# Router logits from unscaled tokens, and the order of the experts' first weight loads

## The chip, the cores and the metric

The kernel runs on one core of one Trainium2 chip. The metric is the device time of one execution in microseconds (us). The median of three runs of the kernel before is 3573.34 us (3571.9 to 3573.92).

## The reference, cut to what matters

The model is two blocks over 512 tokens of width D = 1024, all in float32. The change lies in the end of the second block, between the mixer's output projection and the mixture of experts:

```
x  = x + merged @ w_out
h2 = x * rsqrt(mean(x * x, -1) + 1e-6) * ffn_norm_g          # rmsnorm_2
g_logits = h2 @ w_rg + b_rg                                  # 4 groups
e_logits = h2 @ w_re + b_re                                  # 32 experts
grp      = argmax(g_logits);  the two best of the group's 8 experts, gates from softmaxes
y[token] += gate * (silu(h2 @ w_gate[e]) * (h2 @ w_up[e])) @ w_down[e]   # d_expert 512
out = rmsnorm_2(x + y, final_norm_g)
```

Each expert has three matrices of 2 MB; 32 experts are 201 MB, and every one of them is loaded once.

## The kernel before, in words

Tokens stand in SBUF twice, as `xT` (x) and `hT` (normed x), channels on the partitions: 8 tiles of 128 channels (`KT`), 512 columns of tokens in two halves of 256 (`m.halves`, `TH`), each half being two groups of 128 (`HT`; `TT` = 4 in all). The second mixer runs half by half; the change touches its second half's last part, `second_merge`, which is three calls of `project` (a 1024x1024 product of 8 output tiles; weights in four slots, prefetched by SP as slots come free). Every `project` and every stage is a block, at whose end all engines meet; an instruction of a later block waits for the slowest engine of the block ahead.

`SplitNorm` spreads the norm ahead of the experts over these calls. Behind the second `project`, `sums_of_first` lets SP issue four small router loads and then the first two expert loads (`near.load`: gate and up matrices of pair 0), while TensorE sums the first half's squares (ones as weights). In the third `project` (w_out, line L351 with `up_a`), VectorE adds each tile to x (L2849), and applies the norm to a tile of the first half (L470). Behind it, `rest_of_second` does the same for the second half in a chain: squares (ScalarE), sum (TensorE, L452), mean, root, reciprocal, product (VectorE, L470), then logits with the router as weights (TensorE, L515; 36 weight columns, 256 tokens moving), and a copy (ScalarE, L523).

`route` is the first block of the last stage. TensorE turns the logits and then hT to rows (tokens on partitions); ScalarE copies the rows and stores them to DRAM as `h_kept` (L3597, its own queue q10). VectorE picks groups and experts, and places tokens: each expert has 64 slots, two experts are a pair of 128 rows, 16 pairs. It ends with `mo_columns`, the list of tokens of every pair. SP meanwhile loads gate and up of pair 1 into the far two of four ring slots (`load_pair`, L3133, queue q1; 4 MB each); the second of the two waits until all of `h_kept` is stored. GpSimd waits for `mo_columns` and `h_kept`, then gathers the rows of pairs 0 and 1 (L3149, queue q0).

`run_experts` is the next block. Per pair: TensorE turns the gathered rows (L3162), multiplies gate and up (L3176, 16 products of two records each per matrix), turns the hidden rows (L3188) and multiplies down (L3201). SP refills a ring slot when its matrix has been used: down of pair 0 goes where gate of pair 0 was, and so waits for `g_made`; gate of pair 2 waits for `u_made`; and so on through 48 loads, the last down matrices in four parts. `combine` adds the rows up at the end.

Of the kernel before, what the change touches and what calls it, by code (L numbers as in the profile page):

```python
# [5 lines left out]
P = 128  # L6
# [427 lines left out]
class SplitNorm:  # L434


    def __init__(self, m, own, scale, router, near):
        self.m, self.scale, self.near = m, scale, near
        self.rstd = own.enter_context(m.nc.sbuf_tensor("end_rstd", [P, T], F32, side="right"))
        self.router, self.bias, self.load_router, self.router_landed = router  # L440
        self.logits = self.rstd[0:NG + NE, :]
        self.logits_summed = m.sem("logits_summed")
        self.squared, self.summed, self.rooted, self.normed = (m.sem(f"end_{x}") for x in ("squared", "summed", "rooted", "normed"))

    def square(self, act, half, t):
        act.activation(half.h[:, t, :], half.x[:, t, :], ACT.Square).then_inc(self.squared, 1)

    def sum_up(self, pe, half, kept0):
        pe.wait_ge(self.m.tile_kept, kept0 + 1)
        for t in range(KT):  # L450
            pe.wait_ge(self.squared, KT * half.j + t + 1)
            ins = pe.matmul(self.m.ps[0][:, 0:TH], self.m.ones[:, :], half.h[:, t, :], start=(t == 0), stop=(t == KT - 1))  # L452
        ins.then_inc(self.summed, 1)

    def root(self, act, half):
        r = self.rstd[:, half.tokens]
        act.wait_ge(self.rooted, 2 * half.j + 1)
        act.activation(r, r, ACT.Sqrt).then_inc(self.rooted, 1)

    def mean(self, dve, half):  # L460
        dve.wait_ge(self.summed, half.j + 1)
        dve.tensor_scalar(self.rstd[:, half.tokens], self.m.ps[0][:, 0:TH], 1.0 / D, EPS, ALU.mult, ALU.add).then_inc(self.rooted, 1)

    def invert(self, dve, half):
        r = self.rstd[:, half.tokens]
        dve.wait_ge(self.rooted, 2 * half.j + 2)
        self.m.dve.link(dve, dve.reciprocal(r, r))

    def apply(self, dve, half, t):
        dve.scalar_tensor_tensor(out=half.h[:, t, :], in0=half.x[:, t, :], scalar=self.scale[:, t:t + 1],  # L470
                                 in1=self.rstd[:, half.tokens], op0=ALU.mult, op1=ALU.mult).then_inc(self.normed, 1)

    def sums_of_first(self, block, made0, kept0):
        first = self.m.halves[0]

        @block.sync
        def _(sp):
            self.load_router(sp)
            self.near.load(sp)

        @block.scalar
        def _(act):
            for t in range(KT):
                self.square(act, first, t)

        @block.tensor
        def _(pe):
            self.sum_up(pe, first, kept0)

        @block.vector  # L490
        def _(dve):
            self.mean(dve, first)

    def squares_of_second(self, block, made0, kept0):
        first, second = self.m.halves

        @block.scalar
        def _(act):
            self.root(act, first)
            for t in range(KT):  # L500
                act.wait_ge(self.m.tile_kept, kept0 + t + 1)
                self.square(act, second, t)

    def rest_of_second(self, block, made0, kept0):
        second = self.m.halves[1]

        @block.tensor
        def _(pe):
            self.sum_up(pe, second, kept0)
            self.router_landed(pe)  # L510
            pe.wait_ge(self.m.tile_kept, kept0 + KT)
            for half in self.m.halves:
                for t in range(KT):
                    pe.wait_ge(self.normed, KT * half.j + t + 1)
                    ins = pe.matmul(self.m.ps[1][0:NG + NE, half.tokens], self.router[:, t, :], half.h[:, t, :],  # L515
                                    start=(t == 0), stop=(t == KT - 1))
            ins.then_inc(self.logits_summed, 1)

        @block.scalar
        def _(act):  # L520
            self.root(act, second)
            act.wait_ge(self.logits_summed, 1)
            self.m.act.mark(act.copy(self.logits, self.m.ps[1][0:NG + NE, 0:T]))  # L523

        @block.vector
        def _(dve):
            self.mean(dve, second)
            self.invert(dve, second)
            for t in range(KT):
                self.apply(dve, second, t)  # L530
# [2276 lines left out]
def second_merge(m, half, y, projected, up_a, w_up_ssd, w_out, scale_y, scaled, end=None):  # L2807

    nc = m.nc
    with ExitStack() as own:  # L2810
# [6 lines left out]
        def load_gates(block, made0, kept0):  # L2817
            @block.scalar
            def _(act):
                for j in range(4):  # L2820
                    act.dma_start(gates[:, 4 * j:4 * j + 4, :],
                                  projected[4 * j:4 * j + 4].rearrange("k p t -> p k t")).then_inc(landed, 16)
                act.wait_ge(landed, 64)
# [11 lines left out]
        def ready(pe, b, k):  # L2835
            if b == 0:
                pe.wait_ge(scaled, k + 1)
            if b == 4 and k == 0:
# [7 lines left out]
                after=end and end.sums_of_first)  # L2846
# [3 lines left out]
        if end:  # L2850
            first = m.halves[0]
            project(m, w_out[0], KT, lambda k: up_a[:, k, :], KT, keep, other=end.squares_of_second,
                    setup=lambda dve: end.invert(dve, first), hook=lambda dve, t: end.apply(dve, first, t), after=end.rest_of_second)
# [17 lines left out]
def load_router(m, own, w_rg, b_rg, w_re, b_re):  # L2871
# [9 lines left out]
    def load(sp):  # L2881
        for dst, src in parts:
            sp.dma_start(dst, src).then_inc(landed, 16)
# [3 lines left out]
def route(m, turned_logits, bias, gate, dest, extra_expert, columns, meanwhile, store_rows, first_rows_in, h_rows, x_rows):  # L2887
# [4 lines left out]
    nc = m.nc  # L2892
    with ExitStack() as tmp:
# [44 lines left out]
        logits_made, ex_made, counted, ready = (m.sem(f"mo_{x}") for x in ("logits", "exps", "counted", "iotas"))  # L2938
        h_turned, x_turned, rows_kept = (m.sem(f"mo_{x}") for x in ("h_turned", "x_turned", "rows_kept"))
        spread, listed, columns_made = (m.sem(f"mo_{x}") for x in ("spread", "listed", "columns_made"))  # L2940
        with nc.Block() as block:
# [6 lines left out]
            def _(pool):  # L2948
# [3 lines left out]
                iota(down4[:, :], [[-1, NG]], NG, 0)  # L2952
# [14 lines left out]
            def _(pe):  # L2967
# [9 lines left out]
                for t in range(TT):  # L2977
                    ins = pe.transpose(m.ps[0][:, t * 64:t * 64 + NG + NE], turned_logits[:, t * P:(t + 1) * P],
                                       m.ident[0:NG + NE, 0:NG + NE])
                ins.then_inc(logits_made, 1)  # L2980
# [15 lines left out]
            def _(act):  # L2996
                def keep(dst, done, banks, store=None):
                    for n in range(2 * TT):
                        act.wait_ge(done, n + 1)
                        act.copy(dst[:, n // 2, (n % 2) * 512:(n % 2 + 1) * 512], banks[n % len(banks)][:, :]).then_inc(rows_kept, 1)  # L3000
                        if store and n % 2:
                            store(act, n // 2, rows_kept)

                act.wait_ge(ex_made, 1)
                act.activation(ex[:, :, :], ex[:, :, :], ACT.Exp).then_inc(ex_made, 1)
                keep(h_rows, h_turned, m.ps[4:8], store_rows)
                act.wait_ge(ex_made, 3)
                act.activation(e2[:, :, :], e2[:, :, :], ACT.Exp).then_inc(ex_made, 1)
                keep(x_rows, x_turned, m.ps[4:8])

            @block.vector
            def _(dve):
# [3 lines left out]
                dve.wait_ge(ready, 1)  # L3016
                dve.wait_ge(logits_made, 1)
# [768 lines left out]
```

## Time and profile before

| | us |
|---|---|
| median of three runs | 3573.34 |
| profiled execution, device time | 3574.43 |
| its span, first to last instruction | 3572.7 |
| PE busy in the span | 2700.8 (76%) |
| DMA traffic | 1006.32 MB, mean 282 GB/s |

The span is what the trace shows; the device time lies 1.73 us above it. A time in the rows counts from the span's start. PE is TensorE's matmuls, PEld its weight loads, DVE VectorE, ACT ScalarE, POOL GpSimd, SP the engine that issues most DMAs. An ending q (SPq) marks what an engine's sequencer does. One float32 product shows as two records.

### The profile page before, as it was taken

Reading aid. Unit: us, or ns where it says so; the run is one execution under the profiler, and the core shown is the slowest. Engines: PE = TensorE matmul, PEld = TensorE weight load, DVE = VectorE, ACT = ScalarE, POOL = GpSimd, SP = SyncE. Lnnn points to the kernel's source line nnn. Section 1 sums busy time; section 2 is a strip of 40 time slices with the busy share of each in tenths; the row PEclk is TensorE's granted clock in tenths of the full one; section 3 lists DMA queues with packets and bytes.
Section 4 is the critical chain, followed back from the end, with each engine's and each line's share of the span. In section 5 each row is a group of like instructions: output and inputs, shape, how many; then the busy total and the mean of one; then the engine's idle time right before and its main releaser. Section 6 shows DMA issues by size and latency. Waiting matters only on the chain. (4 is left out here: it accounts for less than half of the span.)

```text
span 3572.7 us, 44757 instructions
## 1 busy us (share of the span) xinstructions
PE 2700.8 (76%) x17746; PEld 1947.3 (55%) x17746; DVE 2109.8 (59%) x4097; ACT 595.0 (17%) x1235; POOL 1307.6 (37%) x1086
## 2 busy tenths in 40 slices
PE   6877463579960286999966576989999888787787
PEld 5766453464420174888844364778887667222232
DVE  6547989877759879989987886242222544000001
ACT  1121003100000012222212200132222321000001
POOL 0001476767767676777655666000000000000000
PEclk8988786789985597999977788989999889899898
DMA  8516798989999897999987799313332335899997
GB/s 330 190 59 212 259 338 283 324 325 363 389 376 371 324 372 251 385 376 393 392 314 275 271 388 352 101 60 97 99 104 75 107 118 214 347 428 428 428 428 320
DMA packets 390751, 1006.32 MB, mean 282 GB/s; under 512 B 30381, under 2 KB 234515, under 8 KB 375699
## 3 DMA queue, kind: packets, MB, share of 16 engines
q0 software_dynamic: 150912, 549.52, 41.0%
q1 hardware_dynamic: 211856, 406.65, 31.0%
q10 hardware_dynamic: 27779, 47.38, 3.7%
q8 instruction: 134, 2.20, 0.3%
q14 instruction: 70, 0.57, 0.0%
HBM read 971.99 MB, written 31.46 MB: 281 GB/s over the span
## 5 line engine op out<-in xcount | busy, mean ns | idle before, releaser
L1538 POOL DMA_INDIRECT ring<-in_peer_u_dram,index x512 | 683.7, 1335 | 381.2 <-DVE ring L1616 202.1
L1538 POOL DMA_INDIRECT ring<-in_peer_v_dram,index x512 | 594.2, 1161 | 293.1 <-issue 134.0
L351 PE MATMUL bank<-hT,weights 128*128 128x256 f32 x1984 | 455.1, 393 | 116.3 <-ACTq L142 55.4
L351 PEld LDWEIGHTS bank<-hT,weights 128*128 128x128 f32 x1984 | 392.1, 198 | 178.8 <-issue 108.6
L1933 PE MATMUL bank<-hT,weights 128*128 128x256 f32 x1792 | 417.9, 387 | 3.9 <-DVE weights L2131 3.9
L1933 PEld LDWEIGHTS bank<-hT,weights 128*128 128x128 f32 x1792 | 334.4, 191 | 53.3 <-DVE weights L2131 4.3
L1616 DVE SCALAR_TENSOR_TENSOR ring<-ring,h_rows_a 128x1024 f32<-128x1024 f32 x256 | 304.8, 1221 | 71.9 <-DMA ring<-in_peer_u_dram,index 69.9
L1622 DVE SCALAR_TENSOR_TENSOR h_rows_b<-ring,coef,h_rows_b 128x1024 f32<-128x1024 f32 x238 | 305.2, 1282 | 46.7 <-DMA ring<-in_peer_v_dram,index 26.6
L1616 DVE SCALAR_TENSOR_TENSOR ring<-ring,h_rows_b 128x1024 f32<-128x1024 f32 x256 | 299.9, 1223 | 7.1 <-DMA ring<-in_peer_u_dram,index 6.6
L2950 POOL IOTA mo_down<- 128x4 f32 x1 | 0.1, 145 | 792.5 <-POOLq L160 792.5
L1635 PE MATMUL bank<-ring,weights 128*128 128x512 f32 x512 | 221.9, 596 | 4.3 <-DVE weights L1610 4.3
L3252 DVE COPY weights<-bank 128x512 f32<-128x512 f32 x16 | 11.1, 692 | 292.1 <-PE bank L3188 292.1
L1622 DVE SCALAR_TENSOR_TENSOR h_rows_a<-ring,coef,h_rows_a 128x1024 f32<-128x1024 f32 x127 | 163.1, 1284 | 13.3
L1635 PEld LDWEIGHTS bank<-ring,weights 128*128 128x128 f32 x512 | 97.8, 191 | 127.7 <-issue 127.7
L3149 POOL DMA_INDIRECT weights<-h_kept,mo_columns x16 | 15.0, 938 | 397.8 <-PE bank L3162 379.8
L3176 PE MATMUL bank<-xp_near,weights 128*64 128x512 f32 x512 | 131.7, 674 | 36.3 <-DMA xp_near<-in_w_exp_gate_dram 23.5
L3176 PE MATMUL bank<-xp_far,weights 128*64 128x512 f32 x512 | 123.8, 640 | 34.8 <-DMA xp_far<-in_w_exp_gate_dram 22.6
L1778 PE MATMUL bank<-ident,h_rows_a 128*128 128x128 f32 x16 | 3.7, 424 | 189.0 <-SPq L132 189.0
L2269 DVE TENSOR_TENSOR rc_Y<-rc_Y,bank 128x512 f32<-128x512 f32 x40 | 27.3, 683 | 193.2 <-PE bank L2236 193.2
L351 PE MATMUL bank<-ssd_y,weights 128*128 128x256 f32 x512 | 117.8, 394 | 11.5 <-ACTq L142 8.8
L351 PEld LDWEIGHTS bank<-ssd_y,weights 128*128 128x128 f32 x512 | 101.1, 199 | 28.8 <-issue 13.7
L3176 PEld LDWEIGHTS bank<-xp_near,weights 128*64 128x64 f32 x512 | 42.2, 154 | 121.0 <-issue 95.4
(584 smaller groups left out, 4192.0 us busy)
## 6 DMA issues: line engine op xcount, KB each, us to landing
weights<-in_w_in_dram SPq DMA_DIRECT2D x112, 512.0 KB, 4.0
weights<-in_w_in_dram SPq DMA_DIRECT2D x54, 1024.0 KB, 10.6
xp_near<-in_w_exp_gate_dram SPq DMA_DIRECT2D x9, 4096.0 KB, 34.4
xp_far<-in_w_exp_up_dram SPq DMA_DIRECT2D x9, 4096.0 KB, 33.6
xp_near<-in_w_exp_up_dram SPq DMA_DIRECT2D x7, 4096.0 KB, 33.1
xp_far<-in_w_exp_gate_dram SPq DMA_DIRECT2D x7, 4096.0 KB, 35.6
xp_near<-in_w_exp_down_dram SPq DMA_DIRECT2D x7, 4096.0 KB, 34.5
xp_far<-in_w_exp_down_dram SPq DMA_DIRECT2D x7, 4096.0 KB, 34.5
```

The lines of the kernel that those rows point to most:

```text
L351: ins = pe.matmul(m.ps[b][:, 0:TH], m.weights[:, s, k, c * P:(c + 1) * P], rhs(k), start=(k == 0), stop=(k == k_tiles - 1))
L1538: pool.indirect_dma_start(out=self.ring[:, n % RING, :], out_offset=None, in_=self.tables[table], in_offset=bass.IndirectOffsetOnAxis(ap=s ...
L1616: dve.scalar_tensor_tensor(out=slot, in0=slot, scalar=1.0, in1=row, op0=ALU.mult, op1=ALU.mult, accum_out=dots[:, j:j + 1]).then_inc(self. ...
L1622: dve.scalar_tensor_tensor(out=row, in0=slot, scalar=coef[:, j:j + 1], in1=row, op0=ALU.mult, op1=ALU.add).then_inc(self.free, 1)
L1635: ins = pe.matmul(bank[:, :], diag[:, j % self.DIAGS, :], self.ring[:, n % RING, h * 512:(h + 1) * 512], start=(j in (0, PICKS)), stop=(j ...
L1778: ins = pe.transpose(m.ps[k][:, t * P:(t + 1) * P], rows[:, t, k * P:(k + 1) * P], m.ident[:, :])
L1933: ins = pe.matmul(self.m.ps[3 + pair % 2][:, c * TH:(c + 1) * TH], self.weights[:, (i + 2) % self.SLOTS, k % (KT // 2), c * P:(c + 1) * P] ...
L2269: dve.tensor_tensor(dst[:, :, :], dst[:, :, :], bank3(5 + j), ALU.add).then_inc(xy_kept, 1)
L2950: iota = lambda ap, pat, b, cm: c.link(pool, pool.iota(ap, pat, base=b, channel_multiplier=cm, allow_small_or_imprecise_dtypes=True))
L3149: pool.indirect_dma_start(out=self.xr[:, p % 2, :], out_offset=None, in_=self.h_rows, in_offset=bass.IndirectOffsetOnAxis(ap=columns[:, p: ...
L3176: ins = pe.matmul(m.ps[2 + j][q, :], self.xT[:, k, q], self.ring[slots[j]][:, h, k * DE:(k + 1) * DE], start=(k == 0), stop=(k == KT - 1))
L3252: dve.tensor_copy(self.hidT[:, :, :].rearrange("p k r -> p (k r)"), self.m.ps[4][:, :]).then_inc(self.h_kept, 1)
```

## The change

The logits are now computed from x itself: the router's weights are multiplied once by the norm's gain (`scale_router`, VectorE), tokens become the weights of TensorE and the 36 router columns move, so that logits come out with tokens on the partitions, and the row factor 1/rms (`end_inv`) is applied when the bias is added. hT holds x times gain only (`weigh`, ScalarE, both halves during the w_out product); the factor is applied where ScalarE copies the turned rows. Squares are added tile by tile on VectorE (`add_square`), and TensorE sums them with one column of ones. The router's loads go from SP, behind the second product, to ScalarE's queue in the first product. In `route`, VectorE no longer waits for GpSimd's ten constants at its start, only later for them, and both Exp move behind the stores. Loads: up of pair 1 leaves `route` and is issued in `run_experts` behind both gathers' landing; down of pair 0 is loaded in two halves, the first released when half of pair 0's gate product has used the first half of its slot (`halfway`); TensorE waits for that first half ahead of its loop over the pairs.

```diff
+    def multiply(self, pe, half):
+        for i in range(HT):
+            t0 = half.j * HT + i
+            for t in range(KT):
+                ins = pe.matmul(self.logits[:, t0, :], half.x[:, t, i * P:(i + 1) * P], self.router[:, t, :],
+                                start=(t == 0), stop=(t == KT - 1))
...
+    def sum_up(self, pe, half):
+        pe.wait_ge(self.added, (KT - 1) * (half.j + 1))
+        for i in range(HT):
+            t0 = half.j * HT + i
+            ins = pe.matmul(self.sums[half.j][:, i:i + 1], self.squares[:, t0 * P:(t0 + 1) * P], self.m.ones[:, 0:1],
+                            start=True, stop=True)
...
     def rest_of_second(self, block, made0, kept0):
...
         def _(pe):
-            self.sum_up(pe, second, kept0)
-            self.router_landed(pe)
             pe.wait_ge(self.m.tile_kept, kept0 + KT)
-            for half in self.m.halves:
-                for t in range(KT):
-                    pe.wait_ge(self.normed, KT * half.j + t + 1)
...
+            self.multiply(pe, second)
+            self.sum_up(pe, second)
...
+                end.root(act, second)
+                for n in range(2 * TT):
+                    act.wait_ge(h_turned, n + 1)
+                    if n == 0:
+                        act.wait_ge(inverted, 1)
...
+                    if n % 2:
+                        store_rows(act, n // 2, rows_kept)
...
+            for s in range(2):
+                sp.wait_ge(x.x_landed[s], 16)
+            x.load_pair(sp, 1, 1, 3)
+            sp.wait_ge(halfway, 1)
+            x.load_part(sp, 2, 0, 4, 0, half_landed)
             sp.wait_ge(x.g_made, 1)
-            x.load_pair(sp, 2, 0, 4)
+            x.load_part(sp, 2, 0, 4, 1, x.w_landed[0])
...
+            x.up(pe, 0, (0, 1), (16, 16), halfway=halfway)
             x.turn_x(pe, 1, 1, 0)
+            pe.wait_ge(half_landed, 16)
```

SP's program before, and then now, behind the second product of `second_merge` (mo_w and mo_b are the router, xp_near the first two ring slots):

```order
L287 DMA weights<-in_w_out_dram 128x8x256 x4
L476 UNCONDITIONAL_BRANCH
L2883 DMA mo_w<-in_w_router_group_dram 128x8x4
L2883 DMA mo_b<-in_b_router_group_dram 128x4
L2883 DMA mo_w<-in_w_router_expert_dram 128x8x32
L2883 DMA mo_b<-in_b_router_expert_dram 128x32
L3269 DMA xp_near<-in_w_exp_gate_dram 128x2x4096
L3269 DMA xp_near<-in_w_exp_up_dram 128x2x4096
```

```order
L287 DMA weights<-in_w_out_dram 128x8x256 x4
L503 UNCONDITIONAL_BRANCH
L3309 DMA xp_near<-in_w_exp_gate_dram 128x2x4096
L3309 DMA xp_near<-in_w_exp_up_dram 128x2x4096
L160 UNCONDITIONAL_BRANCH
```

The four router loads have left SP, so that the two expert loads follow the w_out weights directly.

SP's program before, and then now, from `route` into `run_experts` (L2941 and L2969 are the end of `route`; xp_far is the other two slots):

```order
L3133 DMA xp_far<-in_w_exp_gate_dram 128x2x4096
L3133 DMA xp_far<-in_w_exp_up_dram 128x2x4096
L2941 UNCONDITIONAL_BRANCH
L3347 UNCONDITIONAL_BRANCH
L3290 TENSOR_LOAD mo_extra_expert
L3290 ISA x2
L3133 DMA xp_near<-in_w_exp_down_dram 128x2x4096
L3133 DMA xp_near<-in_w_exp_gate_dram 128x2x4096
```

```order
L3165 DMA xp_far<-in_w_exp_gate_dram 128x2x4096
L2969 UNCONDITIONAL_BRANCH
L3388 UNCONDITIONAL_BRANCH
L3331 TENSOR_LOAD mo_extra_expert
L3331 ISA x2
L3165 DMA xp_far<-in_w_exp_up_dram 128x2x4096
L3178 DMA xp_near<-in_w_exp_down_dram 128x2x2048 x2
L3165 DMA xp_near<-in_w_exp_gate_dram 128x2x4096
```

Up of pair 1 now stands behind the engines' meeting and the register load, ahead of down of pair 0, which is two issues.

TensorE's program before and now, around the w_out product (L351 with up_a):

```order
L452 MATMUL bank<-hT,ones 128x256 x8
L160 UNCONDITIONAL_BRANCH
L338 UNCONDITIONAL_BRANCH
L351 MATMUL bank<-up_a,weights 128x256 x64
L507 UNCONDITIONAL_BRANCH
L452 MATMUL bank<-hT,ones 128x256 x8
L515 MATMUL bank<-hT,mo_w 36x256 x16
```

```order
L466 MATMUL bank<-mo_w,xT 128x36 x16
L473 MATMUL bank<-ones,end_squares 128x1 x2
L160 UNCONDITIONAL_BRANCH
L338 UNCONDITIONAL_BRANCH
L351 MATMUL bank<-up_a,weights 128x256 x64
L550 UNCONDITIONAL_BRANCH
L466 MATMUL bank<-mo_w,xT 128x36 x16
L473 MATMUL bank<-ones,end_squares 128x1 x2
```

Ahead of the product and behind it there are now 16 products of 36 columns and two of one column, where there were 8 of 256 columns, and 24.

## Rows read from the trace of the kernel before

**Rows 1.** Busy times, granted clock and DMA by stretch.

```profile
core 0: us, PE busy (x) PEld busy (x) DVE busy (x) ACT busy (x) POOL busy (x), PEclk, DMA share, GB/s
155.00:165.00 10.00, 9.96 (x63) 9.99 (x64) 6.87 (x14) 5.72 (x6) 0.00 (x0) 0.69 0.32 105
...
3016.80:3036.10 19.30, 14.72 (x90) 12.68 (x90) 14.17 (x77) 10.19 (x19) 1.77 (x10) 0.82 0.85 327
3051.40:3064.90 13.50, 11.45 (x42) 4.93 (x44) 0.69 (x1) 1.89 (x3) 0.94 (x1) 0.68 0.13 39
3160.00:3500.00 340.00, 270.62 (x1176) 99.83 (x1172) 22.79 (x33) 25.33 (x43) 8.43 (x9) 0.93 1.01 428
3055.40:3060.00 4.60, 4.58 (x12) 1.64 (x14) 0.00 (x0) 0.26 (x1) 0.40 (x1) 0.50 0.38 114
3060.00:3065.00 5.00, 5.00 (x24) 1.71 (x22) 0.00 (x0) 0.12 (x1) 0.00 (x0) 0.98 0.00 0
```

**Rows 2.** SP's DMA issues in order of time: start, duration, line, destination<-source.

```profile
2968.99 0.58 SPq L2883 DMA_DIRECT2D mo_w<-in_w_router_group_dram  x1
...
2973.97 0.47 SPq L3269 DMA_DIRECT2D xp_near<-in_w_exp_up_dram  x1
3016.83 0.37 SPq L3133 DMA_DIRECT2D xp_far<-in_w_exp_gate_dram  x1
3036.14 0.37 SPq L3133 DMA_DIRECT2D xp_far<-in_w_exp_up_dram  x1
3064.88 0.37 SPq L3133 DMA_DIRECT2D xp_near<-in_w_exp_down_dram  x1
3071.74 0.37 SPq L3133 DMA_DIRECT2D xp_near<-in_w_exp_gate_dram  x1
3080.99 0.37 SPq L3133 DMA_DIRECT2D xp_far<-in_w_exp_up_dram  x1
```

**Rows 3.** Issue to landing in us (last number), issues of 3036 to 3040.

```profile
xp_far<-in_w_exp_up_dram SPq DMA_DIRECT2D x1, 4096.0 KB, 14.2
weights<-h_kept,mo_columns POOLq DMA_INDIRECT x2, 12.8
```

**Rows 4.** The same for issues of 3051 to 3065.

```profile
xp_near<-in_w_exp_down_dram SPq DMA_DIRECT2D x1, 4096.0 KB, 12.8
weights<-h_kept,mo_columns POOLq DMA_INDIRECT x1, 4.5
```

**Rows 5.** Timeline around the w_out product and the end of the mixer's stage.

```profile
2968.38 3.62 PE L452 MATMUL bank<-hT,ones 128*128 128x256 f32 x16
...
2974.89 29.52 PE L351 MATMUL bank<-up_a,weights 128*128 128x256 f32 x128 [2.89 <-PEq L160]
...
3004.45 0.42 DVE L2849 TENSOR_TENSOR xT<-bank,xT 128x256 f32<-128x256 f32 x1 [2.64 <-PE bank L351]
...
3007.79 7.10 PE L515 MATMUL bank<-hT,mo_w 128*36 128x256 f32 x32
...
3014.93 0.58 ACT L523 COPY end_rstd<-bank 36x512 f32<-36x512 f32 x1 [6.15 <-PE bank L515]
```

**Rows 6.** Timeline, TensorE: records of 128 weight columns and few moving columns.

```profile
155.04 10.33 PE L573 MATMUL bank<-ones,ring 128*128 128x1 f32 x64 [0.84 <-PEq L160]
...
336.00 4.69 PE L1183 MATMUL bank<-keysT,qT 128*128 128x128 f32 x40
```

**Rows 7.** Line L1183 alone: ns min/median/max of one record.

```profile
L1183 PEld LDWEIGHTS bank<-keysT,qT x64: 186/192/192, 291.5 to 340.3; 128*128 128x128 f32 x64
L1183 PE MATMUL bank<-keysT,qT x64: 272/275/335, 291.7 to 340.4; 128*128 128x128 f32 x64
```

**Rows 8.** Timeline of `route` and the first pair: routing's start and end, gathers, TensorE.

```profile
3019.27 0.31 DVE L3019 TENSOR_TENSOR mo_logit<-bank,mo_b 128x144 f32<-128x144 f32 x1 [5.42 <-POOL weights L2961]
...
3035.85 0.16 DVE L3091 CAST mo_columns<-bank 128x24 uint32<-128x24 f32 x1
...
3036.88 0.96 POOL L3149 DMA_INDIRECT weights<-h_kept,mo_columns  x1 [17.65 <-DMA h_kept<-weights]
...
3038.15 0.94 POOL L3149 DMA_INDIRECT weights<-h_kept,mo_columns  x1 [0.30 <-issue]
3052.62 1.97 PE L3162 MATMUL bank<-ident,weights 128*128 128x128 f32 x8 [16.85 <-PEq L2941]
...
3055.42 16.29 PE L3176 MATMUL bank<-xp_near,weights 128*64 128x512 f32 x64 [0.83 <-issue]
```

**Rows 9.** Line L2941, end of `route`: ns, start.

```profile
L2941 POOLq DRAIN  x1: 14305/14305/14305, 3037.1 to 3037.1; - x1
```

More of the change, by code:

```diff
@@ L442, in __init__ @@
[L442 to L449, printed above, removed]
-        for t in range(KT):
-            pe.wait_ge(self.squared, KT * half.j + t + 1)
-            ins = pe.matmul(self.m.ps[0][:, 0:TH], self.m.ones[:, :], half.h[:, t, :], start=(t == 0), stop=(t == KT - 1))
+        self.logits = m.ps[0][:, 256:512].rearrange("p (t n) -> p t n", n=64)[:, :, 0:NG + NE]
@@ L453, in sum_up, with average @@
+    def sum_up(self, pe, half):
[4 more added lines that the diff above has]
+                            start=True, stop=True)
         ins.then_inc(self.summed, 1)
+    def average(self, dve, half):
+        q = slice(half.j * HT, (half.j + 1) * HT)
+        dve.wait_ge(self.summed, half.j + 1)
+        dve.tensor_scalar(self.mean[:, q], self.sums[half.j], 1.0 / D, EPS, ALU.mult, ALU.add).then_inc(self.averaged, 1)
@@ L473, in sums_of_first, with weigh, first_hook @@
+    def weigh(self, act, half, t):
+        return act.activation(half.h[:, t, :], half.x[:, t, :], ACT.Identity, scale=self.scale[:, t:t + 1])
+    def first_hook(self, dve, t):
+        if t < KT // 2:
+            for u in (2 * t, 2 * t + 1):
+                self.add_square(dve, self.m.halves[0], self.m.halves[0].h, u)
     def sums_of_first(self, block, made0, kept0):
@@ L2850, in second_merge @@
         if end:
[L2851 to L2853 removed]
+            first, sq = m.halves[0], gates[:, 0:KT, :]
+            project(m, w_out[0], KT, lambda k: up_a[:, k, :], KT, keep, other=end.squares_of_second(sq),
+                    setup=lambda dve: end.average(dve, first), hook=lambda dve, t: end.second_hook(dve, t, sq),
+                    after=end.rest_of_second, ready=end.bank_free)
         else:
@@ L2879, in load_router, with load, route @@
     landed = m.sem("router_landed")
-    def load(sp):
+    def load(eng):
         for dst, src in parts:
-            sp.dma_start(dst, src).then_inc(landed, 16)
+            eng.dma_start(dst, src).then_inc(landed, 16)
     return w, b, load, lambda eng: eng.wait_ge(landed, 16 * len(parts))
-def route(m, turned_logits, bias, gate, dest, extra_expert, columns, meanwhile, store_rows, first_rows_in, h_rows, x_rows):
-    nc = m.nc
+def route(m, end, gate, dest, extra_expert, columns, meanwhile, store_rows, first_rows_in, h_rows, x_rows):
+    nc, second = m.nc, m.halves[1]
     with ExitStack() as tmp:
@@ L3566, in _, with second_experts @@
                 scale(TT - 1, tiles[-1])
-def second_experts(m, router, near, w_gate, w_up, w_down, final_norm_g, h_kept, y_rows, out):
+def second_experts(m, end, near, w_gate, w_up, w_down, final_norm_g, h_kept, y_rows, out):
     nc = m.nc
@@ L3603, in first_rows_in @@
                     work[0].gather_x(pool, p, columns)
-            route(m, *router, gate, dest, extra_expert, columns, meanwhile, store_rows, first_rows_in, h_rows, rows)
+            route(m, end, gate, dest, extra_expert, columns, meanwhile, store_rows, first_rows_in, h_rows, rows)
             run_experts(m, *work, columns, extra_expert, y_rows)
```

167 lines of the change are left out of this document (90 added, 77 removed).

## The prediction

> **What bounds the kernel now.** I read the busy shares by stretch first. From 3160 to 3500 us the DMA share is 1.01 at 428 GB/s [rows 1]: the experts run at the pace of their weight stream, and TensorE (270.62 of 340 us busy) waits for it. The end of the kernel is therefore the moment at which the stream runs without a break, plus what is then still to be loaded at 428 GB/s. So the question is when that moment comes, and with how many loads behind it. SP's issues in order of time answer it [rows 2]: four of 48 loads are out by 3036.14, the fifth, down of pair 0, goes out at 3064.88, and between 3051.4 and 3064.9 the wire carries 39 GB/s, one gather [rows 1]. From 3064.88 on 44 loads remain and the stream does not break again. That issue waits for TensorE's first gate product, which starts at 3055.42; before it stand the turn of the gathered rows at 3052.62, the end of `route`, and the gathers, issued at 3036.88 and 3038.15 [rows 8]. GpSimd's drain at the end of `route` lasts 14.3 us from 3037.13, to 3051.43 [rows 9]: the block ends only when both gathers have landed. The gathers took 12.8 us in the middle [rows 3], because up of pair 1 was issued 0.7 us ahead of them and filled the wire; the third gather, on an empty wire, took 4.5 [rows 4].
>
> **The change, term by term.** The sum is made against the profiled execution, whose device time is 3574.43 us; the median of the runs shown is 1.09 us below it.
>
> *The block ahead of w_out.* What ends it before is SP: router issues from 2968.99, the second expert load issued at 2973.97 and out at 2974.44, then the w_out product at 2974.89 [rows 2, 5], 0.45 us later. With the router loads moved to ScalarE's queue, two products earlier, behind four loads there and ahead of nothing but a wait, SP is through near 2970, and TensorE ends the block instead: 16 products are 32 records, the two sums 4 more, 36 in all. No row has 36 moving columns. The nearest has 128 weight columns and 128 moving: 40 records in 4.69 us, 0.117 each [rows 6]. The row with one moving column gives 10.33/64 = 0.161, at a mean granted clock of 0.69 [rows 1, 6]; at the full one that would be 0.111. I take 0.117, as 36 columns lie between one and 128: 36 x 0.117 = 4.2 us from 2968.38, so w_out starts at 2972.6 + 0.45 = 2973.05, **1.85 us earlier**. Dearer records cost 72 times their excess, both places counted: 3.2 us at 0.161.
>
> The Trainium skill ("TensorE: Matmul & The Clock Gate", § LDWEIGHTS) has a weight load's time follow its columns, P/1.2 ns. That speaks against the swap of roles, 128 columns for 36. By it the 72 records would be 72 x 0.107 = 7.7 us, an estimate, against 8.4 here, and the sum 0.7 us better.
>
> *The end of the mixer's stage.* Before, the last tile is kept at 3004.87 and ScalarE's copy of the logits ends at 3015.51: 10.64 us of sum, mean, root, reciprocal, eight VectorE products and TensorE's 7.10 us [rows 5]. Now TensorE's 36 records follow the kept tile, 4.2 us and about 0.1 of drain; the square and the add of the last tile (two operations of 0.42, as L2849) lie beside them. **6.3 us** go. The next stage starts 1.32 us behind as before (3015.51 to 3016.83, [rows 2, 5]): at 3008.7 instead of 3016.83, 8.15 earlier together. VectorE's adds and ScalarE's `weigh` in the three products are one to three operations of 0.42 us per tile of 3.7 us (29.52/8, [rows 5]): hidden; without that cover they would cost up to 1 us a tile.
>
> *Routing.* The gathers wait for the last of `mo_columns`, written at 3036.01, and the landing of `h_kept`; the trace names the second [rows 8]. Routing's first instruction stood 2.44 us into the stage (3016.83 to 3019.27, [rows 2, 8]), as VectorE waited for GpSimd's constants; mean, root, reciprocal and four products, seven or eight small operations, take about 1 us of that now, so routing and rows gain up to 1.5. But from 3016.80 to 3036.10 the wire carries 327 GB/s, that is 6.3 MB: gate of pair 1 and the stores, 4.19 + 2.10 MB. An earlier issue of the stores does not shrink that, so I price it at **0**, with those 1.5 us as the upper bound. The Exp moved behind the stores are off this path. Gather issue: 3036.88 - 8.15 = 3028.7.
>
> *The gathers alone.* The second is issued 1.27 later and lands 4.5 after, plus 0.3 for sharing the wire with the first: 3034.8. The lower bound of the gain is the old 12.8 [rows 3, 4]. From the drain's end to TensorE's first turn were 1.19 us, which SP needs too: up of pair 1 is issued, and TensorE turns, at 3036.1. Before, that was 3052.62: **16.5 us earlier**, of which 8.15 from above and about 8.3 from the empty wire.
>
> *The stream.* Up of pair 1 is now in it: 4.194 MB at 428 GB/s are 9.8 us, and the third gather, no longer in a gap, 0.52 MB or 1.2. Down of pair 0 can start on the wire at 3036.1 + 11.0 = 3047.1, where before it was issued, on an idle wire too, at 3064.88. **Gain 17.8 us**, if its issue is not late.
>
> *The halves.* Half of the gate product is 16 of 32 records. In 3055.4 to 3060 the granted clock is 0.50 (1.2 GHz) and 12 records pass, then 24 in 5.0 us at 0.98 [rows 1]: 5.5 us for the first half, 8.3 behind the turn's start. First half issued at 3044.4, before 3047.1. The second at 3036.1 + 12.26 = 3048.4 (3064.88 - 3052.62), before 3047.1 + 4.9 = 3052.0. Gate of pair 2 needs 19.1 (3071.74): 3055.2, before 3056.9. Up of pair 2 needs 28.4 (3080.99): 3064.5, before 3066.7. TensorE's wait for the first half would end near 3055 (3.0 us from wire to landing: 12.8 against 9.8), and TensorE comes to it at 3056. So nothing breaks, with 1 to 3.6 us to spare; a whole load, issued at 3048.4, would have come 1.3 us late, which is what the halves save.
>
> The Trainium skill ("DMA: Bandwidth & Descriptors", § Anatomy of one DMA) gives each transfer a fixed 2.0 us beside bytes/436e3. By that rule two halves pay 2.0 us more than one load, and the sum would be 3557.5; but loads that queue up pass at 428 GB/s here, without such a gap.
>
> Sum: 3574.43 - 17.8 = 3556.6 for the profiled execution, 3555.5 for the median.
>
> **Rivals.** (a) *Weights don't overlap with products.* If in the new 36-record stretches each weight load (0.192) and its product (0.275) came one behind the other [rows 7], a record would cost 0.467: 72 x 0.35 = 25.2 us more, and the time 3580.7, slower. The balance tips at 0.364 a record. Against it: the same rows in sequence pass in 0.117. 3%. (b) *The gathers stay slow*, because scattered rows, not the wire, set 12.8: 8.3 us less gain, 3563.8. Against it stands the third gather's 4.5, alone on the wire, though it is one only; for it, that two go together. 9%. (c) *The stream breaks again* in pairs 1 and 2: TensorE starts cold, or the wait for the first half delays it, and a refill is issued late; margins are 1 to 3.6 us, so 2 to 6 us of idle wire: 3557.5 to 3561.5. 13%. (d) *Records at 0.161*: 3558.7. 8%. (e) *Each half pays its fixed part*: an isolated load's 3.0 us beside the wire time [rows 4], once more: 3558.5. Against it: 428 GB/s over 340 us [rows 1]. 3%. (f) *Stores get through earlier*, to the bound: 3554.0. 8%. (g) *The change does not do what it says*, near 0: SP's first loads were never what ended the block, or the gap comes back elsewhere: 2%.
>
> **How the numbers follow.** My forecast has the remaining 54%, and with (f) its own range is 3552 to 3558. The range 3551 to 3564 adds (b), (c), (d) and (e) and leaves out what lies beyond: (a), (g) and two of these together, under 2 in 10. A change of 0.2%, 7.1 us, is about what a measurement of this kernel can tell from none. All cases but (a) and (g) gain over 7.1 by themselves; (b) together with (c) or (d) does not, 3%: faster 0.92, same 0.05, slower 0.03.
>
> **What the changed profile would show.** The w_out product starts near 2973.05; the next stage near 3008.7; 32 records of L466 in 3.7 us; the first gathers landing 4 to 6 us after issue with an empty wire; the drain of GpSimd near 5 us; up of pair 1 issued near 3036; no slice without traffic from 3037 on; halves issued near 3044 and 3048. A stretch of idle wire behind up of pair 1, a w_out start behind 2974.9, or gathers above 8 us would make the prediction wrong.

## The result, and the profile after

| | us |
|---|---|
| changed kernel, median of seven runs | 3569.94 (3559.38 to 3575.03) |
| kernel before, median of seven runs beside it | 3583.05 (3571.9 to 3593.12) |
| ratio, 95% interval | 0.996 (0.9942 to 0.9979) |
| changed kernel, profiled execution | 3572.44, span 3570.7 |

The change makes the kernel faster, by 14.3 us as the ratio has it (7.5 to 20.8). The forecast difference of 17.8 us lies in that interval; the forecast time, 3555.5 (3551 to 3564), does not hold 3569.94. The kernel before, too, came out 9.7 us above the median of its first three runs. So two questions are to be kept apart: how much the changed part saves, and what the rest of the kernel does to the level, the time of the whole. One execution among the runs below, of the load order alone, took 7531.67 us and stands in none of the numbers.

The profiled spans differ by 2.0 us only, yet the changed part is 18.6 us shorter. TensorE's timeline shows where it begins (columns: start, duration, engine, line, operation, and behind the count the idle time before it and what ended it):

```profile
2985.03 3.66 PE L466 MATMUL bank<-mo_w,xT 128*128 128x36 f32 x32
2988.51 0.58 PE L473 MATMUL bank<-ones,end_squares 128*128 128x1 f32 x4
2989.42 29.55 PE L351 MATMUL bank<-up_a,weights 128*128 128x256 f32 x128 [0.32 <-PEq L160]
...
3019.01 0.43 DVE L2875 TENSOR_TENSOR xT<-bank,xT 128x256 f32<-128x256 f32 x1 [2.70 <-PE bank L351]
```

The first router product starts at 2985.03, where the sum that it replaces started at 2968.38 [rows 5]: the code ahead, the same in both, ended 16.65 us later. From this product to the span's end are 3570.70 - 2985.03 = 585.67 us, against 3572.70 - 2968.38 = 604.32 before. I call this the stretch. SP's issues in order of time:

```profile
3024.98 0.37 SPq L3165 DMA_DIRECT2D xp_far<-in_w_exp_gate_dram  x1
3051.93 0.37 SPq L3165 DMA_DIRECT2D xp_far<-in_w_exp_up_dram  x1
3059.98 3.80 SPq L3178 DMA_DIRECT2D xp_near<-in_w_exp_down_dram  x2
3070.28 0.37 SPq L3165 DMA_DIRECT2D xp_near<-in_w_exp_gate_dram  x1
3079.53 0.37 SPq L3165 DMA_DIRECT2D xp_far<-in_w_exp_up_dram  x1
```

The two halves of down of pair 0 are one row: from 3059.98 to the second's end at 3063.78. In place of [rows 2], up of pair 1 now follows the gathers, and down of pair 0 follows it by 8.1 us instead of 28.7. The gathers on GpSimd's timeline, the two landings (median issue to landing, us) and the drain of GpSimd at the end of `route` (duration in ns):

```profile
3044.40 0.96 POOL L3187 DMA_INDIRECT weights<-h_kept,mo_columns  x1 [17.13 <-DMA h_kept<-weights]
3045.66 0.94 POOL L3187 DMA_INDIRECT weights<-h_kept,mo_columns  x1 [0.30 <-issue]
```

```profile
weights<-h_kept,mo_columns POOLq DMA_INDIRECT x2, 4.7
```

```profile
L2969 POOLq DRAIN  x1: 6174/6174/6174, 3044.6 to 3044.6; - x1
```

They took 12.8 [rows 3], and the drain 14.3 us [rows 9]. Busy times by stretch, with the columns of [rows 1]:

```profile
3044.40:3051.90 7.50, 0.00 (x0) 0.00 (x0) 0.09 (x2) 0.00 (x0) 1.89 (x2) 0.50 0.43 140
3057.40:3070.00 12.60, 12.60 (x60) 4.49 (x56) 0.00 (x0) 0.60 (x1) 0.00 (x0) 0.98 1.00 417
3070.00:3160.00 90.00, 78.54 (x360) 29.13 (x360) 7.59 (x11) 7.64 (x13) 3.73 (x4) 0.96 1.01 428
3160.00:3500.00 340.00, 271.96 (x1166) 99.93 (x1162) 22.78 (x33) 25.34 (x44) 8.39 (x9) 0.92 1.01 428
```

The gap of 39 GB/s ahead of down of pair 0 [rows 1] is gone: from 3057.4 on the wire is full and stays so. Left are the gathers' own stretch at 140 GB/s and the start of up of pair 1, issued at 3051.93, whose first packets pass 1.0 us later: 283 GB/s from 3051.9 to 3057.0.

### The profile page after: what moved, and what is told of

The parts are those of the page before. It is cut to its first block and busy times, and to the rows that moved or that the text cites. A ratio compares the mean times of both kernels' runs of the same rounds, so it can differ in the third digit from the quotient of the medians.

```text
span 3570.7 us, 44799 instructions
## 1 busy us (share of the span) xinstructions
PE 2701.2 (76%) x17750; PEld 1958.0 (55%) x17750; DVE 2105.5 (59%) x4099; ACT 600.6 (17%) x1250; POOL 1315.9 (37%) x1086
## 5 line engine op out<-in xcount | busy, mean ns | idle before, releaser
L1562 POOL DMA_INDIRECT ring<-in_peer_u_dram,index x512 | 692.9, 1353 | 381.1 <-DVE ring L1640 202.0
L351 PE MATMUL bank<-hT,weights 128*128 128x256 f32 x1984 | 460.8, 397 | 114.9 <-ACTq L142 55.4
L351 PEld LDWEIGHTS bank<-hT,weights 128*128 128x128 f32 x1984 | 396.9, 201 | 178.3 <-issue 109.2
L351 PE MATMUL bank<-ssd_y,weights 128*128 128x256 f32 x512 | 118.6, 396 | 11.8 <-ACTq L142 9.1
L351 PEld LDWEIGHTS bank<-ssd_y,weights 128*128 128x128 f32 x512 | 101.9, 200 | 29.1 <-issue 14.0
```

Source lines behind the costliest of these rows:

```text
L351: ins = pe.matmul(m.ps[b][:, 0:TH], m.weights[:, s, k, c * P:(c + 1) * P], rhs(k), start=(k == 0), stop=(k == k_tiles - 1))
L1562: pool.indirect_dma_start(out=self.ring[:, n % RING, :], out_offset=None, in_=self.tables[table], in_offset=bass.IndirectOffsetOnAxis(ap=s ...
```

## Experiments

In the runs below stretches are read as above; the time of a step counts from the first router product (or first sum).

**Does the level scatter, or does the change delay the code ahead?** Both kernels once more, unchanged, on one chip.

> The kernel before, unchanged, timed against itself and profiled a second time. In the first two profiles everything from the first router product on is 18.65 us shorter after the change (its start to the span's end: 3570.7 - 2985.03 = 585.67 us after, 3572.7 - 2968.38 = 604.32 before), but the code ahead of it, which the change does not touch, is 16.65 us later. Theory 1, the level scatters: the part ahead of 2968 is a matter of the single execution and the chip, so this second profile of before starts its first sum anywhere between 2965 and 2990, the 604.3 us behind it repeat to within 2 us, and single times spread over 10 us or more while the ratio holds 1.000 within 0.003. Theory 2, the change delays the code ahead of it: here the first sum starts within 3 us of 2968.4 again, and single times lie within 3 us of each other.

> The changed kernel again, profiled and timed beside the kernel before on one chip. Theory 1, the level scatters: the stretch from the first router product to the span's end repeats at 585.7 us within 2, its start falls where it falls, between 2965 and 2990, with no fixed distance to before, and the two medians differ by 18.6 us less or more the scatter of a median, 14 to 23. Theory 2, the change delays the code ahead: the router product starts 5 to 17 us later than the first sum of the kernel before on the same chip, and the medians differ by 2 to 13 us only.

Measured: before against itself 1.0007 (0.9993 to 1.0021), single times 3570.4 to 3592.0; the changed kernel 0.9939 (0.992 to 0.9959) of before, median 3558.14. The medians lie 20.6 us apart. The stretches were 602.47 and 585.61. TensorE's timeline of the second profile of before, then of the changed kernel:

```profile
2976.72 3.62 PE L452 MATMUL bank<-hT,ones 128*128 128x256 f32 x16
2983.36 27.87 PE L351 MATMUL bank<-up_a,weights 128*128 128x256 f32 x128 [3.02 <-PEq L160]
```

```profile
2970.27 3.66 PE L466 MATMUL bank<-mo_w,xT 128*128 128x36 f32 x32
2974.67 29.55 PE L351 MATMUL bank<-up_a,weights 128*128 128x256 f32 x128 [0.32 <-PEq L160]
```

Now it is before that starts later, 2976.72 against 2970.27. The changed code repeats within 0.1 us, the code ahead of it moves by 15 us with no sign of the change in it: theory 1. Where it moves is seen in the first block's experts, whose 1024 gathers of rows end with those of the second table (line, operation, ns min/median/max, first and last start). Before twice, then the changed kernel twice:

```profile
L1538 POOL DMA_INDIRECT ring<-in_peer_v_dram,index x512: 932/1083/2512, 800.2 to 2223.4; - x171
```

```profile
L1538 POOL DMA_INDIRECT ring<-in_peer_v_dram,index x512: 932/1084/2509, 800.0 to 2231.8; - x171
```

```profile
L1562 POOL DMA_INDIRECT ring<-in_peer_v_dram,index x512: 932/1083/2512, 804.0 to 2235.0; - x171
```

```profile
L1562 POOL DMA_INDIRECT ring<-in_peer_v_dram,index x512: 932/1084/2559, 804.1 to 2222.5; - x171
```

The first gather starts at 308 to 310 us in each, the last one between 2222.5 and 2235.0; from there to the first router product are 744.9 to 750.1 us. So most of the scatter arises in these 1914 to 1925 us, ahead of everything that the change touches. The change also touches the two products just ahead of the stretch (squares, router loads) and could have moved a cost there. It did not: in all fourteen profiles of this document, the last gather to the stretch takes 744.9 to 748.0 us with the old code (four) and 743.7 to 750.1 with the new (ten), and the product next to the stretch takes 27.86 or 27.87 us in every one. Nor is the scatter one of chips alone: on each of three chips single times of the kernel before spread over 19 to 26 us, about medians of 3578.7, 3584.8 and 3585.6.

**Which part gives how much?** One kernel has up of pair 1 back in `route`, ahead of the gathers, one the load order alone, one the norm part alone, without halves.

```diff
-            for s in range(2):
-                sp.wait_ge(x.x_landed[s], 16)
-            x.load_pair(sp, 1, 1, 3)
...
-                work[0].load_pair(sp, 0, 1, 2)
+                for j in range(2):
+                    if j:
+                        sp.wait_ge(h_stored, 16 * TT)
+                    work[0].load_pair(sp, j, 1, 2 + j)
```

> The changed kernel with up of pair 1 put back into the routing block, issued when the h rows are stored, ahead of the gathers; the halves stay. Theory, a full wire slows the gathers: they land 11 to 15 us after issue instead of 4.4 and 5.0, GpSimd's drain at the block's end goes from 6.2 to about 14 us, TensorE's first turn comes 8 us later behind the first router product than after the change, and since the first half then waits for TensorE and no longer for the wire, the stretch from the first router product to the end is 604.3 - 8.15 - 3.96 = 592.2 us, 6.5 us longer than the changed kernel. Rival, something else than up of pair 1 made the gathers fast (the earlier stores, or the Exp out of their way): the drain stays below 8 us and the stretch is 585.7 us or up to 3 shorter, as the stream gets up of pair 1 earlier.

Measured: 0.9974 (0.9963 to 0.9986) of before, stretch 596.2. The gathers and the load ahead of them, and the drain:

```profile
xp_far<-in_w_exp_up_dram SPq DMA_DIRECT2D x1, 4096.0 KB, 14.3
weights<-h_kept,mo_columns POOLq DMA_INDIRECT x2, 12.8
```

```profile
L2969 POOLq DRAIN  x1: 14277/14277/14277, 3031.6 to 3031.6; - x1
```

With nothing else changed, 4.7 us become 12.8 and the drain 14.3 again: the load ahead of them on the wire is what made the gathers slow. The Trainium skill ("DMA: Bandwidth & Descriptors", § Queues, rings and completion order) has each DMA engine take turns between queues packet by packet; the trace agrees in so far as gathers of 1.0 MB and a load of 4.2 MB end nearly together, 12.8 and 14.3 us after issue. The stretch is 10.5 us longer than the changed kernel's, not 6.5: some 2.4 us of it lie behind the last weight load's landing (39.7 us from there to the end, 37.2 in the changed kernel), which this edit doesn't touch. TensorE's clock takes them: the last pair's down product, here and then in the changed kernel, runs at a granted clock of 0.81 and 1.00, and the up product ahead of it took 9.81 against 8.54 us, at 0.72 and 0.83.

```profile
3529.39 8.78 PE L3256 MATMUL bank<-xp_far,weights 128*64 128x512 f32 x32 [0.78 <-DVE weights L3292]
```

```profile
3533.46 7.09 PE L3256 MATMUL bank<-xp_far,weights 128*64 128x512 f32 x32 [0.78 <-DVE weights L3292]
```

Of the other 1.6, some 0.7 are wire that gate of pair 2, released by TensorE, reached late (246 GB/s from 3068 to 3069, 377 and 393 up to 3072, where 428 were to be had; an estimate from these); the rest stays unexplained.

The load order alone (before, with that diff reversed, and the halves):

> The kernel before with the load order of the change alone: up of pair 1 behind both gathers' landing, down of pair 0 in two halves; norm, logits and router loads are those of before. Theory, the parts add: the 8.15 us of the earlier stage start are missing and all else is kept, so the gathers land 4 to 5.5 us after issue, and the stretch from the first sum (2968.38 in the first profile) to the end is 604.3 - 18.65 + 8.15 = 593.8 us, 10.5 shorter than before. Rival, the norm part gives little because the wire, which carries gate of pair 1 and the stores, sets when the gathers can go: then the load order alone gives 14 us or more, a stretch of 590 or less. Rival, the load order alone gives less, since part of its gain needs the earlier routing: 597 or more.

Measured: 0.9966 (0.9951 to 0.9981), stretch 592.15, 10 to 12 us shorter than the two of before, between the theory and the first rival; gathers 4.4 and 4.8 us.

The norm part alone (as the first, with down of pair 0 whole):

> The new norm, logits and router loads with the load order of before: up of pair 1 in the routing block ahead of the gathers, down of pair 0 whole. Theory, the parts add: the two profiles of before have the stage start 48.45 and 46.89 us behind their first sum, the changed kernel 39.96 behind its first product, so this part alone is worth 6.9 to 8.5 us, the stretch 595 to 597 us, and the gathers take 12 to 13 us as before. Rival, the earlier start is swallowed by the wire (gate of pair 1 and the stores): 600 or more. Against the run with up of pair 1 in the routing block and halves (592.2 expected, 596.2 found), this one tells what the halves give where TensorE and not the wire sets the refills: by the theory 3.4 us, by the rival, a fixed part for each half, nothing.

Measured: 0.9977 (0.9964 to 0.9989), stretch 595.59, 7 to 9 us shorter than before; gathers 12.1 and 13.1. The parts nearly add: from the mean of before's two stretches, 603.4, they take 11.2 and 7.8, and both together 17.7. On the halves this run says less than hoped: they go out 3.3 us earlier than the whole load here (84.25 against 87.53) and land 2.2 earlier, but the stretch with halves is not shorter (596.2 against 595.59): the last pair's up and down products take 18.6 us there and 15.9 here, by the clock told above. So where TensorE and not the wire sets the refills, the halves give about 2 us, not 3.3; this is argued from two profiles, not shown by a run of its own.

**What do the halves save?**

```diff
-            sp.wait_ge(halfway, 1)
-            x.load_part(sp, 2, 0, 4, 0, half_landed)
             sp.wait_ge(x.g_made, 1)
-            x.load_part(sp, 2, 0, 4, 1, x.w_landed[0])
+            x.load_pair(sp, 2, 0, 4)
...
-            x.up(pe, 0, (0, 1), (16, 16), halfway=halfway)
+            x.up(pe, 0, (0, 1), (16, 16))
             x.turn_x(pe, 1, 1, 0)
-            pe.wait_ge(half_landed, 16)
```

> The changed kernel with down of pair 0 in one load behind the gate product, as before the change. Theory of the prediction, the halves save at least 1.3 us: the whole load goes out at 78.4 us behind the first router product (the second half's time in both profiles of the changed kernel, 78.38 and 78.46), after the wire has run dry behind up of pair 1, so the stretch from the first router product to the end is 586.6 to 588 us instead of 585.6. Rival, each half pays a fixed part of its own: the whole load gains that back, stretch 583 to 585.6. A difference of 1 us can't be told from the timed medians, whose runs spread over 10 us, but from the stretch, which repeated within 0.1 us (585.68, 585.61).

Measured: 0.9955 (0.9941 to 0.9969), stretch 585.87. The load's issue and its time to landing, then that of the second half in the changed kernel, issued at 3063.41:

```profile
3052.80 0.37 SPq L3165 DMA_DIRECT2D xp_near<-in_w_exp_down_dram  x1
```

```profile
xp_near<-in_w_exp_down_dram SPq DMA_DIRECT2D x1, 4096.0 KB, 12.5
```

```profile
xp_near<-in_w_exp_down_dram SPq DMA_DIRECT2D x1, 2048.0 KB, 12.5
```

The whole matrix lands 3052.80 + 12.5 - 2974.34 = 90.96 us behind the first product, with halves 3063.41 + 12.5 - 2985.03 = 90.88. Neither theory holds: the halves save nothing here, and cost nothing. The whole load lands 10.2 us behind up of pair 1 (80.8 here), and 9.8 are its time on the wire: though issued at 78.5 only, it left hardly any of the wire idle.

**Can up of pair 1 go out earlier?** First behind the first gather's landing, inside `route`; then the second gather also moves into the experts' block; then four parts for two.

```diff
-            for s in range(2):
-                sp.wait_ge(x.x_landed[s], 16)
-            x.load_pair(sp, 1, 1, 3)
...
                 work[0].load_pair(sp, 0, 1, 2)
+                sp.wait_ge(work[0].x_landed[0], 16)
+                work[0].load_pair(sp, 1, 1, 3)
```

> The changed kernel, but SP issues up of pair 1 inside the routing block as soon as the first gather has landed, instead of behind both and behind the block's end: 63.9 us behind the first router product instead of 67.0, some 3 us earlier, while the last 0.3 MB of the second gather are still under way. Theory, the stream's start is what counts and a load's first bytes come some 2 us behind its issue: the second gather lands at most 1.5 us later, the drain stays below 8 us, and the stretch is 583 to 584.5 us, 1 to 2.5 us below the changed kernel, the rest being lost because the refills then wait for TensorE. Rival, a load on the wire starves a gather at once, as up of pair 1 did before the change: the second gather takes 9 to 13 us, the block ends that much later, and the stretch is 588 to 594.

> As the run that issues up of pair 1 behind the first gather's landing, and the second gather moves out of the routing block to the head of the experts' block on GpSimd. Theory, the block's end waits for the gathers it issued, so with one of them the drain falls from 6.2 to 4 to 4.7 us, TensorE's first turn comes 1.5 to 2 us earlier (65 to 65.6 us behind the first router product instead of 67.0), all refills with it, and the stretch is 581 to 583.5 us; the second gather, now beside up of pair 1, takes 10 to 13 us but is needed only for pair 1's turn, 17 us later. Rival, the second gather lands too late or the first pair is no longer what paces the start: 584.5 or more.

> The run with one gather in the routing block, and down of pair 0 in four parts instead of two, each issued when a quarter of pair 0's gate product is done. There the first half was issued at 74.34 us behind the first router product and landed at 84.42, 6.35 behind up of pair 1 (78.07), where 4.9 us are its wire time: some 1.4 us of idle wire. Theory, that idle wire is TensorE's pace and a finer release closes it: the first quarter goes out near 72.5, the whole matrix has landed near 88 instead of 89.4, and the stretch is 583 to 583.8 us instead of 584.7. Rival, each part pays a fixed part of its own, or the later refills (gate of pair 2 at 84.6) then become what breaks the stream: 584.5 or more.

Measured: 0.9933 (0.992 to 0.9945), stretch 586.49; 0.9943 (0.993 to 0.9956), stretch 584.68; the four parts, run once, 584.48. The first run misses its range; its stage started 1.45 us later, for a w_out product that began 0.35 us later and took 30.66, but without that it would still be 585.0. Its gathers didn't starve (4.3 and 5.1 us), so its rival fell too. On an idle wire a load's first packets pass 1.0 us behind its issue (3052.9 for 3051.93 above), not the 2 that the theory took. With one gather in `route` the drain is 4.6 us, as the theory had it, yet the stretch is only 1.0 us shorter, on the rival's side: the first pair is no longer what paces the start. Four parts give 0.2 more, again the rival's side, if by a hair. The wire in the four-part run says why:

```profile
3039.00:3047.00 8.00, 7.17 (x22) 3.33 (x24) 0.69 (x1) 1.87 (x2) 1.87 (x2) 0.55 0.98 406
3047.00:3062.00 15.00, 13.42 (x68) 5.28 (x66) 1.38 (x2) 1.19 (x2) 0.94 (x1) 1.00 1.00 408
```

The wire was full (DMA share 0.98 to 1.00): what had looked like 1.4 us of idle wire was, in the main, gathers. These versions are 1.0 and 1.2 us below the changed kernel in the stretch, which a timed comparison here can't show.

**Why does the clock fall in the w_out product?** In nine of ten profiles with the new router products (one of them the run below) the w_out product takes 29.55 us (30.66 in the tenth), in three of four with the old code 27.86 or 27.87, and 29.52 only in the one that the prediction read [rows 5]. Here 64 columns move instead of 36.

```diff
-                ins = pe.matmul(self.logits[:, t0, :], half.x[:, t, i * P:(i + 1) * P], self.router[:, t, :],
-                                start=(t == 0), stop=(t == KT - 1))
+                n = 64 if t < KT - 1 else NG + NE
+                flat = self.router.rearrange("p t n -> p (t n)")
+                ins = pe.matmul(self.wide[:, t0, 0:n], half.x[:, t, i * P:(i + 1) * P],
+                                flat[:, t * (NG + NE):t * (NG + NE) + n], start=(t == 0), stop=(t == KT - 1))
```

> The changed kernel with 64 instead of 36 columns moving in the router products (the 28 more are neighbouring router columns, written beside the logits and not read). In both profiles of the changed kernel the granted clock is 0.50 for some 3.9 us at the start of the w_out product, which takes 29.55 us; in the second profile of before it stays at 1.00 there and the product takes 27.87. Theory, what TensorE does in the new products ahead makes the clock fall, and more moving columns prevent it: w_out takes 27.9 us, the stage starts 38.3 to 38.7 us behind the first router product instead of 39.96, the stretch is 584 to 584.6 us instead of 585.6, at 3.7 to 4.2 us for the 32 records. Rival, the clock falls there all the same (a meeting of the engines, or chance, as in the first profile of before): 29.5 us, stage at 39.9 to 40.5, stretch 585.6 to 586.2.

Measured, run once: stretch 585.64. TensorE's timeline, and the granted clock (eighth column, behind POOL's busy time) ahead of and in the product:

```profile
2983.91 3.66 PE L469 MATMUL bank<-mo_w,xT 128*128 128x64 f32 x32
...
2988.31 29.55 PE L351 MATMUL bank<-up_a,weights 128*128 128x256 f32 x128 [0.32 <-PEq L160]
```

```profile
2984.00:2987.80 3.80, 3.80 (x37) 3.80 (x35) 1.61 (x4) 0.00 (x0) 0.00 (x0) 1.00 0.67 214
2989.00:2992.00 3.00, 3.00 (x8) 2.37 (x7) 0.00 (x0) 0.10 (x1) 0.00 (x0) 0.50 0.95 404
```

The clock falls to 0.50 (1.2 GHz) all the same, behind 32 records without a pause. What makes it fall stays open: it fell in ten of ten profiles with the new products and in one of four without them, so it goes with the new code but does not need it. Besides, 64 columns take as long as 36: 3.66 us for 32 records. The Trainium skill ("TensorE: Matmul & The Clock Gate", § LDWEIGHTS) has a weight load's time follow the weight columns, 0.107 us for 128; the row agrees with 0.114 a record.

**What makes the level scatter?** Other data for the first block's 1024 gathers: neighbouring rows (`fixed` holds 32 blocks of 128 row numbers in order), so that block's result is another one.

```diff
...
-                in_offset=bass.IndirectOffsetOnAxis(ap=self.index[:, tile, j:j + 1], axis=0)
+                in_offset=bass.IndirectOffsetOnAxis(ap=self.fixed[:, j % 32:j % 32 + 1], axis=0)
```

> The kernel before with other data for the 1024 row gathers of the first block's experts stage (309 to 2223 us): in place of the 128 rows that the tokens picked, each takes 128 neighbouring rows of the same table, 32 such blocks in turn, so the first block's result is another one. In ten profiles so far the last of these gathers starts anywhere between 2222.5 and 2238.0 us, while the 745 us behind it repeat within 4 and the end of the kernel within 2. Theory, scattered rows in DRAM are what makes the level scatter: with neighbouring rows the times of this kernel lie within 6 us of each other, where the kernel before spread over 22 us (3569.2 to 3592.6 in 29 runs). Rival, the scatter has another source (the clock of VectorE's or TensorE's work in that stage, or the wire's own pace): a spread of 12 us or more stays.

> The changed kernel with the same other data. Theory: spread within 6 us as well, the stretch from the first router product to the end 585.6 us within 1.5 as before, and so the medians of this pair differ by what the change is worth in the traces, 17 to 18.7 us. Rival, part of the gain is given back ahead of the changed code: 14 us or less between the medians of the pair, at equal spread.

Measured: 0.9984 (0.9969 to 0.9999) and 0.9908 (0.9895 to 0.9922) of the kernel before, times from 3568.8 to 3586.0 and from 3549.6 to 3566.6; stretches 602.85 and 585.42. The spread of 17 us stays in both, so scattered rows are not its source, and medians 25.9 us apart, with such a spread, don't settle the gain. The source stays open. In fourteen profiles the time from the first to the last of these gathers ran from 1913.2 to 1930.4 us. In the four shown above they grow apart along the way: 5 us at the end of the first half of the second table's gathers (1210.6 to 1215.5), 12.5 at the last one.

## Why the prediction was wrong

**The step that failed** is the last one, from the sum to the time: "Sum: 3574.43 - 17.8 = 3556.6 for the profiled execution, 3555.5 for the median." It took one execution, and three runs that happened to lie 2.0 us apart, as the level of the whole kernel. The runs show a level that moves: before had 3571.9 to 3593.1 in its seven runs, 3569.2 to 3592.6 in 29 later ones; the changed kernel 3559.4 to 3575.0, and 3551.6 to 3565.0 in six later ones. The range 3551 to 3564 was made of the terms' bounds alone; nothing in it stood for the part that the change doesn't touch. For those six later runs the median, 3558.14, lies inside it, for the seven above outside: the level alone decides that. By it also the sign "a w_out start behind 2974.9" came true (2989.42), though counted from the first product w_out starts 2.1 us earlier than before. What moves the level stays open.

**The difference** was sized well: 17.8, against 604.32 - 585.67, 602.47 - 585.61 and 602.85 - 585.42, that is 18.6, 16.9 and 17.4. Step by step, from the first router product or sum in us:

| step | predicted | measured |
|---|---|---|
| w_out product starts | 4.67 | 4.39 |
| next stage starts | 40.3 | 39.95 |
| first gather issued | 60.3 | 59.37 |
| second gather landed | 66.4 | 65.66 |
| up of pair 1 issued | 67.7 | 66.90 |
| first half, second half | 76.0, 80.0 | 74.95, 78.38 |
| gate, up of pair 2 | 86.8, 96.1 | 85.25, 94.50 |
| end | 586.5 | 585.67 |

*The norm part* was priced at 8.15 us, from a profile of before whose w_out product had lost 1.66 us to the clock (29.52 against 27.86). Three other profiles of that code start the next stage 46.6 to 46.9 us behind the first sum, not 48.45; against these the part is worth 6.65 to 6.94. A loss like it stands in every profile with the new products, unforeseen. That the next stage starts within 0.4 us of the forecast is therefore luck: the one profile that the prediction read had happened to lose the same. *The halves* were priced at 1.3 us and gave 0.1: TensorE reached the second half's release 1.6 us sooner, at 78.4, ahead of the 78.7 at which the wire was to be free, and up of pair 1 landed at 80.9 only. *Records* took 0.114 us, not 0.117. *Routing*, from the stage's start to the gather, went from 20.05 us (19.55 in the second profile) to 19.42, near the gain of 0 that was taken.

The rivals: (a) and (d) fell with records of 0.114 us, at which weight loads overlap with products; (b) fell with gathers of 4.7 us; (c) fell with a wire that is full from 3057.4 on; (e) fell with the whole load, which lands no earlier than the two halves; (f) is at most 0.64 us here; (g) fell with the shorter stretch. On (e): the Trainium skill ("DMA: Bandwidth & Descriptors", § Anatomy of one DMA) fits its 2.0 us to single transfers on GpSimd's path, and the prediction put it on SP's queued loads; there the second half and the whole load land 90.88 and 90.96 us behind the first product.

## What to carry to other kernels

A forecast of a time needs the scatter of the parts that a change does not touch; where the runs shown are few, the difference is the better forecast, and the level's spread belongs into the range. To measure an edit that is smaller than the scatter, cut the trace at an instruction ahead of the edit and compare the stretch behind it, in more than one profile of each: here those of the kernel before differ by 1.8 us among themselves. A small gather that others wait for wants an empty wire: hold the next large load until it has landed.

## What the runs showed of the hardware

A drain at the end of a block on GpSimd lasted until the gathers issued there had landed: 14.3, 6.2 and 4.6 us with two slow ones, two fast ones and one. The 2 MB halves landed 5.0 us apart (issued 3.4 apart, 10.9 and 12.5 us to landing), so loads that queue up paid no fixed part each here. TensorE's clock fell to 1.2 GHz though it had been busy for 4.07 of the 4.37 us ahead, in the first profile after the change.
